# The band of a sliding-window attention: mask products on VectorE, or a mask strip added in PSUM

### Which function is being tuned?

```python
def attend(q, k, v, mask=None, sink=None):
    s = jnp.einsum('bqhgd,bkhd->bhgqk', q, k, preferred_element_type=jnp.float32) * (HEAD_DIM ** -0.5)
    if mask is not None:
        s = jnp.where(mask, s, NEG)
    ...
def window_attention_with_context(q, k, v, k_ctx, v_ctx, sink):
    ...
        local = (jnp.abs(kpos[None, :] - qpos[:, None]) <= WINDOW) & (kpos[None, :] >= 0) & (kpos[None, :] < t)
        mask = jnp.concatenate([local, ctx_mask], axis=1)
        return attend(qi, jnp.concatenate([kw, k_ctx], axis=1), jnp.concatenate([vw, v_ctx], axis=1), mask, sink)
```

### What does the change do?

In the second layer a band slot begins with one matmul for each head: the identity times a strip of `far`, a bf16 tile of seven 128 x 128 blocks that hold 0 inside the band and -1e30 outside. The score products are then accumulated on it. The exponential reads the sum. The products of PT with the triangles, and the wait for them ahead of `at2`, are gone; VectorE fills `far` and the identity once at the start of the stretch. To make room, the four `sq` tiles of that stretch move behind `xc`.

```diff
-                        for pack in ((1, -1), (0, 3), (2, 4)):
+                        for pack, far0 in (((1, -1), 3), ((0, 3), 1), ((2, 4), 0)):
...
                             sl.append(ps)
+                            far_at[id(ps)] = far0
...
+        if L == 1:
+            far = ar.alloc("far", [128, 7, 128], BF16)
+            ident = ar.alloc("ident", [128, 128], BF16)
         bp["h2"] = ar.alloc("h2", [128, KC, TP], BF16)
-        two["sq"] = [ar.alloc("sq", [128, 512], BF16) for _ in range(4)]
         here = ar.top
         two["xc"] = [ar.alloc("xc", [128, 512], F32) for _ in range(XC[2])]
+        two["sq"] = [ar.alloc("sq", [128, 512], BF16) for _ in range(4)]
...
                 ps = score(s)
+                edge = o.far_at.get(id(s["sl"]))
+                if edge is not None:
+                    pe.wait_ge(sg["d_set"], "far")
+                    w = s["sl"][-1][3] + s["sl"][-1][2]
                 for hf in range(2):
-                    for kc, c0, ncol, at, lo, hi in s["sl"]:
+                    if edge is not None:
+                        mm(ps[:, hf, 0:w], lhsT=ident[:], rhs=far[:, edge:edge + w // 128, :].rearrange("p b n -> p (b n)"), start=True, stop=False)
+                    for pi, (kc, c0, ncol, at, lo, hi) in enumerate(s["sl"]):
                         i = mm(ps[:, hf, at:at + ncol], lhsT=b["KT"][:, hf, u["c"] // 4, kc * 128:(kc + 1) * 128],
-                               rhs=b["QA"][:, u["c"], u["q0"] + c0:u["q0"] + c0 + ncol], start=True, stop=True)
+                               rhs=b["QA"][:, u["c"], u["q0"] + c0:u["q0"] + c0 + ncol], start=edge is None, stop=edge is None or pi == len(s["sl"]) - 1)
...
                 pe.wait_ge(sg["a_x"], s["g"])
-                if any(x[4] or x[5] for x in s["sl"]):
-                    pe.wait_ge(sg["d_m"], s["g"])
...
-            elif k == "at1" and any(x[4] or x[5] for x in s["sl"]):
-                b = buf[(s["st"].grp, s["st"].L)]
-                pt = b["PT"][s["x"] % len(b["PT"])]
-                dve.wait_ge(sg["a_x"], s["g"])
-                for kc, c0, ncol, at, lo, hi in s["sl"]:
-                    for on, e0, mk in ((lo, at, maskB), (hi, at + ncol - 128, maskA)):
-                        if on:
-                            p = pt[:, :, e0:e0 + 128]
-                            i = tt(out=p, in0=p, in1=mk[:].unsqueeze(1).broadcast_to([128, 2, 128]), op=ALU.mult)
-                            i.then_inc(*sg["d_m"].mark(s["g"]))
+            elif k == "begin2" and s["L"] == 1:
+
+                v.memset(far[:], 0.0).then_inc(*sg["d_set"].mark("far0"))
+                dve.wait_ge(sg["d_set"], "far0")
+                for i, mk in ((0, maskB), (2, maskA), (3, maskB), (5, maskA), (6, maskA)):
+                    tsc(out=far[:, i, :], in0=mk[:], scalar1=-1.0, scalar2=-NEG, op0=ALU.add, op1=ALU.mult).then_inc(*sg["d_set"].mark())
+                tt(out=ident[:], in0=maskA[:], in1=maskB[:], op=ALU.mult).then_inc(*sg["d_set"].mark("far"))
```

More of the change, by code:

```diff
@@ L22 @@
 EPS = 1e-6
+NEG = -1e30
 LN_THETA = float(np.log(10000.0))
@@ L351, in proj @@
         yield from run_pipe(gens)
+    far_at = o.far_at = {}
     def units(st):
@@ L668 @@
         "a_set a_ad a_q a_v a_u a_vb a_x a_n a_z a_up "
-        "d_set d_mod d_ad d_q d_rope d_v d_vb d_m d_n d_wo d_up d_dn d_bar "
+        "d_set d_mod d_ad d_q d_rope d_v d_vb d_n d_wo d_up d_dn d_bar "
         "g_set g_ad g_q g_n g_z").split()
```

### What did one profiled run look like?

One profiled execution on the slowest core, in us unless ns is written; L12 is line 12 of the kernel. 1 busy time (PEld: TensorE's weight loads), 2 busy tenths in 40 slices (PEclk: granted clock), 3 DMA queues, 4 the chain that ended last, 5 costly groups with the idle time before them and its releaser, 6 DMA issues.

```text
span 3124.7 us, 47698 instructions; the slowest of 8 cores (3106.4 to 3124.7 us)
## 1 busy us (share of the span) xinstructions
PE 2609.2 (84%) x14688; PEld 1392.7 (45%) x14850; DVE 1709.1 (55%) x2793; ACT 1698.5 (54%) x2340; POOL 832.4 (27%) x855
## 2 busy tenths in 40 slices
PE   1777768899989789999967767677787997999999
PEld 0343324344434356666633333233333443666666
DVE  2455603455521389559535666367777336881881
ACT  1566446788866257337316766356666543660660
POOL 1233201222210134224223444022222112440440
PEclk9988889999999999999989889889999999999999
DMA  9243095212234654674682000622222458339436
GB/s 176 70 102 68 5 191 126 44 38 48 40 78 100 190 127 78 113 141 74 113 163 81 28 28 1 158 48 44 53 44 51 101 123 227 70 62 180 89 62 148
DMA packets 124097, 287.82 MB, mean 92 GB/s; under 512 B 26184, under 2 KB 53576, under 8 KB 110536
## 3 DMA queue, kind: packets, MB, share of 16 engines
q0 software_dynamic: 25792, 145.11, 27.4%
q1 hardware_dynamic: 98056, 139.65, 16.1%
HBM read 376.03 MB, written 53.62 MB: 138 GB/s over the span
## 4 chain that ended last, share of the span: by engine, by line
PE 60%; DMA 11%; DVE 11%; ACT 7%; issue 7%; POOL 1%; SPq 1%; another core or an unknown queue 1%; DVEq 0%; ACTq 0%; POOLq 0%
PE psall L911 36%; PE psall L1074 12%; PE psall L1021 5%; PE psall L1039 5%; DMA xc<-xs 4%; DMA xc<-xp 3%; ACT PT L1191 3%; DVE xc L1334 2%; DVE zt L1446 1%; DMA rb<-r_mid 1%; PE psall L964 1%; DVE asb L1410 1%; DMA mring<-w_mod 1%; PE psall L939 1%; DVE PT L1403 1%
## 5 line engine op out<-in xcount | busy, mean ns | idle before, releaser
L911 PE MATMUL psall<-h,ring 128*128 128x343 bf16 (+2 forms) x5595 | 965.7, 330 | 96.4 <-DVE zt L1448 60.4
L1191 ACT ACTIVATE PT<-psall,gn 128x1024 bf16<-128x1024 f32 (+1 forms) x592 | 628.7, 1104 | 413.3 <-PE psall L1021 392.5
L911 PEld LDWEIGHTS psall<-h,ring 128*128 128x128 bf16 x5632 | 543.5, 98 | 495.1 <-issue 150.3
L1198 ACT ACTIVATE zt<-psall,cwT 128x341 f32<-128x341 f32 (+2 forms) x704 | 472.5, 671 | 357.7 <-PE psall L911 314.5
L1074 PE MATMUL psall<-actT,ring 128*128 128x341 bf16 (+2 forms) x2803 | 473.1, 327 | 9.3 <-DVE actT L1455 8.0
L1074 PEld LDWEIGHTS psall<-actT,ring 128*128 128x128 bf16 x2816 | 274.5, 98 | 195.8 <-issue 15.8
L1039 PE MATMUL psall<-PT,VA 128*128 128x512 bf16 (+3 forms) x1222 | 321.5, 355 | 35.6 <-DVE asb L1410 31.3
L1546 POOL TENSOR_TENSOR actT<-zt,zt 128x341 bf16<-128x341 f32 (+1 forms) x264 | 240.1, 910 | 404.0 <-ACT zt L1205 262.8
L1021 PE MATMUL psall<-QA,KT 128*128 128x512 bf16 (+3 forms) x1223 | 324.6, 357 | 25.9 <-DVE dummy L898 17.2
L1442 DVE SCALAR_TENSOR_TENSOR zt<-psall,cwT,zt 128x342 f32<-128x342 f32 (+1 forms) x528 | 303.2, 574 | 57.7 <-DVE zt L1440 3.7
L1440 DVE SCALAR_TENSOR_TENSOR zt<-psall,cwT,zt 128x342 f32<-128x342 f32 (+1 forms) x528 | 298.9, 566 | 4.8 <-ACT zt L1198 3.1
(11 more groups left out here) (145 smaller groups left out, 2552.1 us busy)
## 6 DMA issues: line engine op xcount, KB each, us to landing
ring<-w_up POOLq DMA_DIRECT2D x66, 1024.0 KB, 8.6
ring<-w_down POOLq DMA_DIRECT2D x48, 704.0 KB, 9.8
xc<-xs SPq DMA_DIRECT2D x128, 256.0 KB, 6.2
mring<-w_mod POOLq DMA_DIRECT2D x24, 1024.0 KB, 12.8
xc<-xp SPq DMA_DIRECT2D x64, 256.0 KB, 9.2
xs<-xc SPq DMA_DIRECT2D x64, 256.0 KB, 7.5
xc<-xs SPq DMA_DIRECT2D x64, 170.5 KB, 17.4
rb<-r_mid SPq DMA_DIRECT2D x36, 256.0 KB
```

Source lines behind the costliest of these rows:

```text
L911: last = mm(out, lhsT=l, rhs=r, start=(i == 0), stop=(i == len(pairs) - 1))
L1191: ac(out=pt[:, :, 0:w], in_=score(s)[:, :, 0:w], func=AF.Exp, bias=negB[:, st.L:st.L + 1], scale=0.125).then_inc(*sg["a_x"].mark(g))
L1198: ac(out=buf[(s["ph"], st.L)]["zt"][s["x"] % (7 if st.S else 4)][:, 0:ln], in_=one_bank(s["fring"], s["m"])[:, a0:a0 + ln], func=AF.Identi ...
```

### How long did it take before?

| | |
|---|---|
| median of 3 runs (lowest, highest) | 3274.36 us (3135.83, 3431.87) |
| profiled execution, its time | 3126.28 us |
| profiled execution, span of the slowest core (core 2) | 3124.7 us |
| PE, DVE, ACT busy over the span | 84%, 55%, 54% |
| PE, DVE, ACT busy in 2150 to 2250 us | 78.13, 71.38, 62.16 of 100 us |
| PE, DVE, ACT busy in 2450 to 2550 us | 92.34, 34.21, 62.01 of 100 us |
| granted TensorE clock in these two stretches | 0.95, 0.98 of full speed |

### Did it help?

Run time stayed within half a per cent, down by 0.45%.

Over 20 executions of each kernel the median fell from 3136.97 us to 3118.82 us; the ratio of the times is 0.9955, 95% interval [0.9934, 0.9975], about 14 us of 3137: a gain, of under half a per cent. (Some executions of either kernel run with a lower granted clock on one die and are left out of every ratio here; they are why three runs of before could have a median of 3274.36 us.)

A forecast was written before the change was run, and what follows sets the result against it. No engine fills the shared stretch; a chain through TensorE, VectorE and ScalarE bounds it, TensorE nearest to full. Adding 42 us and relieving 50 gives -8 us: 3118 us beside the profiled 3126.28, range 3065 to 3250 us.

The forecast's parts named there:

- 42 us added on TensorE: Shared attention and MLP stretch: 192 identity products on TensorE take 40 us, about 42 at a granted clock of 0.95.
- 50 us of relief: Same stretch: TensorE's waits for VectorE fall by 50 us once nothing stands ahead of the convolution.
- the base of 3126.28 us: Whole kernel before the change: time of the profiled execution, beside which the forecast of 3118 us was set.
- two thirds of the 72 us: TensorE's waits for line 1448 (53.4 us) and the accumulator's copy (18.5 us): two thirds go, 50 us.
- The 88 us of work: VectorE in the stretch: the band's products keep it busy for 51.8 + 36.5 = 88 us, and all go.
- The price of one product: Identity product on TensorE: 0.217 us for 512 columns, from eight products taking 1.74 us.
- lie on the path, except where it would have stood idle: TensorE in the stretch: nearest to full, so its added 42 us lengthen the path except during idle time.
- The rival that the forecast named: TensorE's waits for line 1448 come from ScalarE's pace and two banks; all but 10 of 42 us stay, 3158 us; no separate chance.

### Why was the prediction right, and where its terms were off?

The forecast was 3118 us, 8 us under the kernel before, as the balance of 42 us added on TensorE and 50 us of relief. Measured were 3118.82 us and a ratio of 0.9955, about 14 us, with the stage (the stretch between two barriers in which latent attention and the context tokens' MLP share the engines) 20 us shorter. The mechanism of the relief, the sign and the near cancellation were right; both terms were too large, and the cost more so than the relief. That the time came within 1 us of the forecast is luck: the base of 3126.28 us was one execution, below the median of twenty, 3136.97 us, and the errors of the two terms, 24 and 12 us, have opposite signs in the sum.

**The main cause.** VectorE works in order, and the band's products stood in its queue behind exponentials and ahead of the convolution of the filler (the context tokens' MLP, merged in between the attention's slots), which gives that filler's two PSUM banks back to TensorE. Taking them out without any replacement shortened the stage by 38 us (608.7 to 570.4 us in the median core); putting the identity products in their place (with the strip's fill, 2 us of VectorE, and the moved `sq` tiles) gave 18 us back (588.6 us). 38 less 18 is the 20 us that the stage gained.

**The relief: 50 us forecast, 38 measured.** The forecast took two thirds of the 72 us that TensorE waited for the convolution's last product and for the accumulator's copy. With the band removed alone, the first wait fell from 52.5 to 33.4 us in the mean of the eight cores, and the second did not fall at all (18.5 to 19.3): there is one accumulator, and TensorE's 16 waits for the copy, 1.2 us each, are about as long as the copy itself (1.22 us), which in turn waits for TensorE's own last product of the unit. All of TensorE's waits together fell by 27 us. Another 9.5 us came from a place that the forecast did not have: the rest of the stage, with the same matmuls, became shorter while its mean granted clock rose from 0.945 to 0.964. The clock would account for the size (482.6 us x 0.945 / 0.964 is 473.1 us, as measured), but this was not tested by itself.

**What of VectorE mattered.** The forecast named both its work and its waiting for the exponentials. That was right: put back on VectorE in the changed kernel, 240 products on unused tiles without a wait cost 16 us of stage, the waits without the products 12 us, and the mask products with their waits 27 us. The 88 us of work, though, were not what VectorE gains: its busy time fell by 56 us when the band alone went, since the products' durations overlap (78.7 us with overlap counted once) and other work of VectorE took 17 us longer.

**The identity: 42 us forecast, 18 measured.** The price of one product was right, 0.217 us from start to start. The step that failed is that the 42 us "lie on the path, except where it would have stood idle", with the idle time then counted on the relief's side alone. Against the kernel without a band, the identity put 33 us on TensorE and took 17 us out of its waits: it came later to banks that it would have waited for. That 33 and not 40 us were added goes in part with the clock, 0.971 in place of 0.964 (by proportion some 3 us, an estimate); the other 4 us are open. With VectorE's masks kept beside the identity, 30 us were added and 22 us of waits vanished, so the stage grew by only 7 us. A kernel that makes every identity product twice took 25 us more of stage than the changed one: 37 us were added, and only 12 us of waits went. In these three steps, each read in one profiled execution, the less of the waits an addition removes, the nearer its cost comes to the columns' 40 us; over more executions the third step looks smaller, near 20 us (an estimate: the kernel with the doubled products has the mean span of the kernel before, whose stage is 20 us longer than the changed one's).

**The other side.** The rival that the forecast named, for a slower kernel, was that TensorE's waits come from ScalarE's pace and the filler's two banks, so that all but 10 of the 42 us stay, with 3158 us. It fell: with the band removed alone TensorE's waits for the convolution dropped by 19 us. But part of it holds: 33 us of that wait stay with no band work on VectorE at all.

**The ratio is smaller than the stage.** In the profiles the mean of the eight spans fell by 20 us (3113.9 to 3093.7), as much as the stage, the slowest only by 13 (3124.7 to 3111.5): in the profiled execution after the change the spans lie further apart (38 us from first to last, 18 before), and the core that ended last began the stage at 1960.4 us, 15 us behind the median core. Over many executions less of this is left: the slowest core lay 19.7 us above the mean of the eight after the change, and 15.7 us in executions of the kernel before.

### What carries over to other kernels?

An operation in an in-order queue costs its own time and the time that everything behind it stands while it waits; price both, and look at which buffers the work behind it gives back. Work added to an engine that is busy for most of a stage but waits in short pieces can cost less than its own length, as long as such waits for others are left: subtract the waits that the later arrival makes needless, and allow for a second helping that costs more. When a change adds on one engine and removes on another, measure the two halves alone: here they were -38 and +18 us, and the sum alone would have confirmed two wrong terms.

### What did the runs show of the hardware that was not expected?

The granted clock of TensorE moved with its waiting also within a busy stage. With the same matmuls, the kernel whose band was removed alone had 27 us less of waits in the stage and a mean clock of 0.964 of full speed, against 0.945; with the identity products made twice, and the fewest waits (70.3 us), it was 0.975. The falls go with the longer stalls. In the kernel before, on its slowest core, the clock read 1.00 in every stretch of 5 us from 2065 to 2125 us, although TensorE was busy for as little as 3.31 us of one and waited up to 1.7 us at a time; from 2050 to 2055 us, inside a stall of 8.1 us, and in the 5 us behind, it read 0.50, the lower of its two levels (1.2 and 2.4 GHz). Eight filler products after a short wait for the convolution, and eight after a long one, where the clock read 0.79 from 2130 to 2135 us:

```profile
2065.02 1.89 PE L911 MATMUL psall<-h,ring 128*128 128x512 bf16 x8 [0.97 <-DVE zt L1448]
```

```profile
2129.36 3.21 PE L911 MATMUL psall<-h,ring 128*128 128x512 bf16 x8 [5.35 <-DVE zt L1448]
```

The eight behind the long wait took 1.32 us more. The longest wait for the convolution was 5.4 us before, 3.0 us with the band removed alone and 2.3 us after the change, each on the slowest core of its profile. The Trainium skill's page "TensorE: Matmul & The Clock Gate" says that activity releases the throttle (section "Part 1: The HAM clock gate"); the order of the seven kernels measured agrees, from 126.0 us of waits at 0.945 to 70.3 us at 0.975. That all of the 9.5 us on the same matmuls is the clock is argued from this and was not measured by itself.
